# Hybrid mLSTM / Mamba-2 step: pair loop unrolled on TensorE, group norm in two parts, decay exponents on two engines, causal mask in the scores

**Profiler page.** One profiled execution on the slowest core, in us unless ns is written; L12 is line 12 of the kernel. 1 busy time (PEld: TensorE's weight loads), 2 busy tenths in 40 slices (PEclk: granted clock), 3 DMA queues, 4 the chain that ended last, 5 costly groups with the idle time before them and its releaser, 6 DMA issues. The chain is left out here.

```text
span 3175.9 us, 65067 instructions
## 1 busy us (share of the span) xinstructions
PE 3079.1 (97%) x23228; PEld 3019.8 (95%) x23228; DVE 2186.9 (69%) x3616; ACT 1444.4 (45%) x2222; POOL 577.6 (18%) x1144
## 2 busy tenths in 40 slices
PE   7999999999999999998999999998899999999997
PEld 7999999999999999998888988988899999999997
DVE  6666667777547776567888778777677764577754
ACT  5343335444334444444444444444454443444443
POOL 2111112111001111013333333233311100011111
PEclk9999999999999999999999999999999999999998
DMA  6454544444454444454555655655444445544444
GB/s 216 150 193 162 181 171 161 169 160 163 152 177 170 158 168 152 164 195 166 182 191 184 217 179 179 217 180 183 161 165 166 160 156 168 179 159 165 153 164 140
DMA packets 92284, 546.03 MB, mean 172 GB/s; under 512 B 11784, under 2 KB 12624, under 8 KB 45024
## 3 DMA queue, kind: packets, MB, share of 16 engines
q1 hardware_dynamic: 72736, 466.98, 43.4%
q0 software_dynamic: 19392, 76.98, 6.5%
HBM read 510.92 MB, written 32.99 MB: 171 GB/s over the span
## 5 line engine op out<-in xcount | busy, mean ns | idle before, releaser
L431 PE MATMUL ps<-hn_hi,w_hi 128*128 128x288 f32 x4896 | 1466.5, 300 | 27.0 <-DVE w_lo L1122 10.9
L432 PE MATMUL ps<-hn_lo,w_hi 128*128 128x288 f32 x4896 | 1450.8, 296 | 0.0
L433 PE MATMUL ps<-hn_hi,w_lo 128*128 128x288 f32 x4896 | 1446.0, 295 | 0.0
L1122 DVE TENSOR_TENSOR w_lo<-w_raw,w_hi 128x1024 fp32r<-128x1024 f32 x960 | 1125.3, 1183 | 388.5 <-ACT w_hi L752 312.1
L431 PEld LDWEIGHTS ps<-hn_hi,w_hi 128*128 128x128 f32 x4896 | 924.3, 189 | 38.4 <-issue 30.8
L433 PEld LDWEIGHTS ps<-hn_hi,w_lo 128*128 128x128 f32 x4896 | 928.3, 190 | 0.0
L432 PEld LDWEIGHTS ps<-hn_lo,w_hi 128*128 128x128 f32 x4896 | 926.3, 189 | 1.1
L752 ACT ACTIVATE w_hi<-w_raw 128x1024 fp32r<-128x1024 f32 x480 | 507.1, 1056 | 497.8 <-PE ps L433 468.5
L754 ACT ACTIVATE w_hi<-w_raw 128x1024 fp32r<-128x1024 f32 (+1 forms) x480 | 443.9, 925 | 436.9 <-PE ps L433 422.6
L432 PE MATMUL ps<-act_lo,w_hi 128*128 128x288 f32 x1408 | 415.4, 295 | 0.0
L433 PE MATMUL ps<-act_hi,w_lo 128*128 128x288 f32 x1408 | 415.0, 295 | 0.0
(11 more groups left out here) (290 smaller groups left out, 3245.8 us busy)
## 6 DMA issues: line engine op xcount, KB each, us to landing
w_raw<-wf_up_in SPq DMA_DIRECT2D x176, 1024.0 KB, 4.8
w_raw<-wf_down_in SPq DMA_DIRECT2D x128, 704.0 KB, 4.1
w_raw<-wb_in_in SPq DMA_DIRECT2D x80, 1024.0 KB, 4.9
w_raw<-wa_in_in SPq DMA_DIRECT2D x47, 1024.0 KB, 4.8
w_raw<-wb_out_in SPq DMA_DIRECT2D x32, 1024.0 KB, 4.9
w_raw<-wa_out_in SPq DMA_DIRECT2D x16, 1024.0 KB, 4.9
b_sT<-b_sT_in POOLq DMA_DIRECT2D x32, 512.0 KB, 4.9
b_s<-b_s_in POOLq DMA_DIRECT2D x32, 512.0 KB, 4.0
```

The costliest lines, as they stand in the source:

```text
L431: nc.tensor.matmul(out, w_hi[:, s, col], hi[:, t, :], start=first and k == 0, stop=False)
L432: nc.tensor.matmul(out, w_hi[:, s, col], lo[:, t, :], start=False, stop=False)
L433: m = nc.tensor.matmul(out, w_lo[:, s, col], hi[:, t, :], start=False, stop=end)
L1122: TT(w_lo[:, s, cols], w_raw[:, s, cols], w_hi[:, s, cols].bitcast(F32), ALU.subtract).then_inc(w_low, 1)
```

**Old kernel.**

- median of 3 runs: 3179.93 us (3178.86 to 3181.77)
- profiled execution, its own time: 3177.54 us
- its span: 3175.9 us
- mean granted TensorE clock: 0.986 of full
- busy: TensorE / VectorE / ScalarE / GpSimd: 97% / 69% / 45% / 18%
- mean DMA rate: 172 GB/s

**Computes.**

```python
def step(hs, inp):                       # one chunk of 128 tokens, 8 groups x 8 heads
    xc, dtc, Bc, Cc = inp
    acum = jnp.cumsum(dtc * A_gr, axis=1)
    seg = acum[:, :, None] - acum[:, None, :]
    decay = jnp.exp(jnp.where(causal, seg, -jnp.inf))
    cb = jnp.einsum('btgn,bsgn->btsg', Cc, Bc)
    wts = cb[..., None] * decay * dtc[:, None]
    y = jnp.einsum('btsgr,bsgrp->btgrp', wts, xc)
    y = y + jnp.einsum('btgn,bgrpn->btgrp', Cc, hs) * jnp.exp(acum)[..., None]
    ...

def _gated_group_rmsnorm(y, z, w):
    g = y * jax.nn.silu(z)
    g = g.reshape(y.shape[:-1] + (B_GROUPS, B_DINNER // B_GROUPS))
    g = g * lax.rsqrt(jnp.mean(g * g, axis=-1, keepdims=True) + EPS)
    return g.reshape(y.shape) * w
# the normed y then goes through w_out (4096 x 2048); the mLSTM also keeps n_new = decay * n + sum_s w_state * k
```

**Change tried.**

- TensorE's loop over the last four groups is written out (VectorE and ScalarE keep theirs), and so is the first out-projection part after group 7, now in halves of four tiles, the first halves of chunk 0 ahead of the mixing's first part; the last part gives the first halves of two chunks before their second halves.
- The group norm is two functions: the root at the end of slot 9, the four tiles in slot 0 of the next group, after its weight splits; TensorE waits for these tiles one by one.
- Of a pair's two heads, VectorE makes the first's exponents (two operands now, no mask) and ScalarE the second's with Relu; the mask is multiplied into the scores as VectorE takes them out of PSUM, where ScalarE copied them.
- In the mLSTM a column of ones in `a_vt` gives the normaliser, where two one-column matmuls stood.

```diff
@@ TensorE: mLSTM state
-                    mm(ps[:, M3, 0:A_DV], a_kw[:, 0, :], a_vt[:, 0, :], True, False)
-                    mm(ps[:, M3, 0:A_DV], a_kw[:, 1, :], a_vt[:, 1, :], False, True)
-                    mm(ps[:, M3, A_DV:A_DV + 1], a_kw[:, 0, :], ones[:, 0:1], True, False)
-                    mm(ps[:, M3, A_DV:A_DV + 1], a_kw[:, 1, :], ones[:, 0:1], False, True)
+                    mm(ps[:, M3, 0:A_DV + 1], a_kw[:, 0, :], a_vt[:, 0, :], True, False)
+                    mm(ps[:, M3, 0:A_DV + 1], a_kw[:, 1, :], a_vt[:, 1, :], False, True)
@@ TensorE: Mamba groups
                         if j == 1:
                             wait(pe, proj_taken, u.times(10).plus(EA_BIN))
-                            wait(pe, b_glo, u.times(4).plus(-4))
                         if 0 < j < 9:
                             for e in range(2):
                                 wait(pe, res_added, outs.plus(2 * (j - 1) + e - 1))
-                                gemm(c.plus(2 * j), e, *b_out, range(4, 12), at=8 * e, done=e == 1)
+                                gemm(c.plus(2 * j), e, *b_out, range(4, 12), at=8 * e, done=e == 1,
+                                     each=(lambda k: wait(pe, b_glo, u.times(4).plus(-8 + max(k - 3, 0))))
+                                     if j == 1 and e == 0 else None)
...
-            with pe.Fori(0, 2) as i:
-                c, added = Count(C_BIN + 40, (i, C_BTURN)), Count(ED_BIN, (i, KT))
-                b_group(Count(4, (i, 2)), 0, c, Count(3, (i, 2)), outs=added)
-                b_group(Count(5, (i, 2)), 1, c.plus(18), Count(4, (i, 2)), after=added)
-            for j in range(10):
-                if j == 0:
-                    b_mix(Count(7), 1, 0)
+            for i in range(2):
+                c, added = Count(C_BIN + 40 + C_BTURN * i), Count(ED_BIN + KT * i)
+                b_group(Count(4 + 2 * i), 0, c, Count(3 + 2 * i), outs=added)
+                b_group(Count(5 + 2 * i), 1, c.plus(18), Count(4 + 2 * i), after=added)
+            def out_half(c, e, tiles, h, ready=None):
+
+                gemm(c, (N_BIN + 2 * ((c.base - C_BIN) % 2) + e) % 4, *b_out, tiles, h == 0, h == 1, at=8 * e + 4 * h,
+                     done=e == 1 and h == 1, each=ready)
+
+            c, added = Count(C_BIN + 96), Count(ED_BIN + 2 * KT)
+            for e in range(2):
+                wait(pe, res_added, added.plus(e - 3))
+                out_half(c, e, range(4, 8), 0)
+            b_mix(Count(7), 1, 0)
+            for e in range(2):
+                out_half(c, e, range(8, 12), 1, (lambda k: wait(pe, b_glo, 25 + k)) if e == 0 else None)
+            for j in range(1, 10):
                 if j < C_PART:
...
-            out_part(Count(C_BIN + 104), N_BIN, Count(ED_BIN + 3 * KT), *b_out, [0, 1, 2, 3, 12, 13, 14, 15], b_glo,
-                     [28 + max(k - 3, 0) for k in range(8)])
+            c, added = Count(C_BIN + 104), Count(ED_BIN + 3 * KT)
+            for m in range(2):
+                for e in range(2):
+                    wait(pe, res_added, added.plus(2 * m + e - 3))
+                    out_half(c.plus(m), e, range(0, 4), 0)
+            for m in range(2):
+                for e in range(2):
+                    out_half(c.plus(m), e, range(12, 16), 1, (lambda k: wait(pe, b_glo, 29 + k)) if m == e == 0 else None)
+            for m in range(2, C_PART):
+                out_chunk(c.plus(m), N_BIN, m, added.plus(2 * m), *b_out, [0, 1, 2, 3, 12, 13, 14, 15])
@@ ScalarE
-                        A(col[0:w, :, b, :], src[0:w, :, b, :], ACT.Copy)
+                        A(col[0:w, :, b, :], src[0:w, :, b, :], ACT.Copy, scale=-1.0 if n == 0 else 1.0)
...
-                    A(b_cb[:, 0:TP + P], ps[:, M0, 0:TP + P], ACT.Copy)
-                    A(b_cb[0:TS, TP + P:SC], ps[0:TS, M0, TP + P:SC], ACT.Copy)
...
-                    wait(act, b_dlog, u.times(4).plus(k + 1))
+                    wait(act, b_rowsr, n.plus(1))
+                    col = lambda b, w: b_nac[0:w, u.value, b, 2 * k + 1:2 * k + 2]
+                    A(b_dec[:, 1, 0:TP], ps[:, M1, 0:TP], ACT.Relu, bias=col(0, P))
+                    A(b_dec[:, 1, TP:TP + P], ps[:, M1, P:TP], ACT.Relu, bias=col(1, P))
+                    A(b_dec[0:TS, 1, TP + P:SC], ps[0:TS, M1, TP:T], ACT.Relu, bias=col(2, TS)).then_inc(b_drelu, 1)
+                    wait(act, b_drelu, n.plus(1))
+                    wait(act, b_dlog, n.plus(1))
                     A(b_dec[:], b_dec[:], ACT.Exp, scale=-1.0).then_inc(b_dexp, 1)
...
-            def b_group_norm(u, p):
+            def b_norm_root(u):
                 wait(act, b_gvar, u.plus(1))
                 A(b_r[:], b_r[:], ACT.Sqrt).then_inc(b_groot, 1)
+
+            def b_norm_tiles(u, p):
                 for k in range(4):
                     wait(act, b_gn, u.times(4).plus(k + 1))
                     A(b_out_hi[:, b_place(u, p) + k, :], work[:, k % 2, :], ACT.Copy).then_inc(b_ghi, 1)
...
+                    if j == 0 and (u.terms or u.base > 1):
+                        b_norm_tiles(u.plus(-2), p)
                     if not (outs and 0 < j < 9):
                         b_tanh_of(u, j)
@@ VectorE
+            V.memset(a_vt[:, :, A_DV:A_DV + 1], 1.0)
...
+            own.link(TS_(future[:], future[:], 1.0, None, ALU.min))
+            TS_(future[:], future[:], -1.0, 1.0, ALU.mult, ALU.add)
...
+                    TT(b_cb[:, 0:TP + P], ps[:, M0, 0:TP + P], future[:, 0:TP + P], ALU.mult)
+                    TT(b_cb[0:TS, TP + P:SC], ps[0:TS, M0, TP + P:SC], future[0:TS, TP + P:SC], ALU.mult)
...
-                    for e in range(2):
-                        col = lambda b, w: b_nac[0:w, uv, b, 2 * k + e:2 * k + e + 1]
-                        STT(b_dec[:, e, 0:TP], ps[:, M0 + e, 0:TP], col(0, P), future[:, 0:TP], ALU.subtract, ALU.max)
...
-                    m.then_inc(b_dlog, 1)
+                    col = lambda b, w: b_nac[0:w, uv, b, 2 * k:2 * k + 1]
+                    TS_(b_dec[:, 0, 0:TP], ps[:, M0, 0:TP], col(0, P), 0.0, ALU.add, ALU.max)
+                    TS_(b_dec[:, 0, TP:TP + P], ps[:, M0, P:TP], col(1, P), 0.0, ALU.add, ALU.max)
+                    TS_(b_dec[0:TS, 0, TP + P:SC], ps[0:TS, M0, TP:T], col(2, TS), 0.0, ALU.add, ALU.max).then_inc(b_dlog, 1)
...
                     if mixes and j == 0:
                         b_mix(mixed, 1 - p, 1)
+                    if j == 0 and (u.terms or u.base > 1):
+                        b_norm_tiles(u.plus(-2), p)
...
                 else:
-                    b_group_norm(mixed, 1 - p)
+                    b_norm_root(mixed)
```

More of the change, by code:

```diff
@@ L211, in trunk @@
             a_kw = sb("a_kw", [P, 3, P], F32, st)
-            a_vt = sb("a_vt", [P, 3, A_DV], F32, st)
+            a_vt = sb("a_vt", [P, 3, A_DV + 1], F32, st)
             a_k3 = sb("a_k3", [3 * TS, P], F32R, st)
@@ L324, in trunk @@
             "b_glo"))
+        b_drelu = sem("b_drelu")
         b_s_in, b_sT_in, b_s_out, b_sp_out, b_steps, b_xhigh, b_xlow, b_blow = map(sem, (
@@ L724, in _ @@
             b_group(Count(3), 1, Count(C_BIN + 30), Count(2))
-            with pe.Fori(0, 2) as i:
-                c, added = Count(C_BIN + 40, (i, C_BTURN)), Count(ED_BIN, (i, KT))
-                b_group(Count(4, (i, 2)), 0, c, Count(3, (i, 2)), outs=added)
-                b_group(Count(5, (i, 2)), 1, c.plus(18), Count(4, (i, 2)), after=added)
-            for j in range(10):
-                if j == 0:
-                    b_mix(Count(7), 1, 0)
-                if j < C_PART:
[L733 to L736, removed]
@@ new lines, in _ @@
+            c, added = Count(C_BIN + 96), Count(ED_BIN + 2 * KT)
[6 more added lines that the diff above has]
+            for j in range(1, 10):
+                if j < C_PART:
+                    out_chunk(c.plus(j), N_BIN, j, added.plus(2 * j), *b_out, range(4, 12))
+                b_mix(Count(7), 1, j)
@@ L1102, in _ @@
                 b_group(Count(5, (i, 2)), 1, c.plus(18), Count(4, (i, 2)))
+            b_norm_tiles(Count(6), 0)
             for j in range(10):
@@ L1107, in _ @@
                     b_mix(Count(7), 1, j + 1)
-            b_group_norm(Count(7), 1)
+            b_norm_root(Count(7))
+            b_norm_tiles(Count(7), 1)
             out_part(Count(C_BIN + 104), ED_BIN + 3 * KT, 3 * KT, 3)
@@ L1288, in a_mix @@
                     TT(a_k3[2 * TS:3 * TS, :], a_kw[0:TS, 2, :], a_k3[0:TS, :].bitcast(F32), ALU.subtract)
-                    TT(a_v3[TS:2 * TS, :], a_vt[0:TS, 2, :], a_v3[0:TS, :].bitcast(F32), ALU.subtract).then_inc(a_klow, 1)
+                    TT(a_v3[TS:2 * TS, :], a_vt[0:TS, 2, 0:A_DV], a_v3[0:TS, :].bitcast(F32), ALU.subtract).then_inc(a_klow, 1)
                     wait(dve, a_otanh, u.times(2).plus(2))
@@ L1553, in b_mix @@
                     wait(dve, b_yst, n.times(2))
-                    for e in range(2):
-                        col = lambda b, w: b_nac[0:w, uv, b, 2 * k + e:2 * k + e + 1]
```

(9 more changed lines are left out.)

**Predicted.** TensorE, busy 97% of the span, was taken to bound the kernel; savings in waits, clock and matmuls, less 2 us for the mask, summed to about 38 us, taken as 36: 3144 us, range 3128 to 3162.

**Effect.** New time over old: 0.9969, so close to no change.

| | before | after |
|---|---|---|
| median of 8 runs | 3180.05 us | 3171.13 us (3168.05 to 3173.62) |
| profiled execution, its own time | 3177.54 us | 3172.43 us |
| its span | 3175.9 us | 3170.8 us |
| mean granted TensorE clock | 0.986 | 0.983 |
| busy: TensorE / VectorE / ScalarE / GpSimd | 97% / 69% / 45% / 18% | 97% / 68% / 46% / 18% |

The ratio after to before is 0.9969, 95% interval 0.9959 to 0.9979: 8.9 us faster by the medians, where 36 us were forecast. The profiled executions differ by only 5 us, and what follows accounts for those 5 us: the one of before was 2.5 us faster than its median, the one of after 1.3 us slower.

The account below looks back on a forecast made before the run.

Parts of the forecast that it names:

- The loop turn: TensorE's loop over two group pairs, Mamba mixer: writing it out saves the 5.8 us stop and about 3.5 us of clock.
- A pair's exponents on two engines: Mamba mixer: VectorE's three decay operations on one head, 0.8 us sooner; thirteen waits lose some 8 us, clock 3 us.
- The mask on VectorE: Scores of each Mamba group: masking moves some 0.6 us per group to VectorE, costing 2 us.
- The splits ahead of the tiles: Between Mamba groups: making the weight splits ahead of the norm's tiles saves 3 us.
- The variance and the normed outputs: Out-projection: first halves ahead of the variance wait and per-tile waits take most of 6.7 and 6.0 us: 10, clock 3.
- The clock: TensorE in the Mamba mixer: shorter stops also save clock, 3.5 us at the loop, 3 for weights, 3 for outputs.
- The one-column matmuls: mLSTM: two fewer a head, four records in about 0.43 us, saving 3.5 us over eight heads.
- The rival: Theory B of the experiments: each saving is real, but the normed tiles' new place loses it again; no chance given.
- the two longest waits: Decay-weight waits between Mamba groups: stay because norm's tiles still precede the next group's decay; gain taken as 36, not 38.
- the way to a slower kernel named beforehand: ScalarE's 32 pairs: Relu needing another table means two 1.3 us loads each, up to 83 us, about 3,225 us; slower: 0.04.

**Why the prediction failed.**

The forecast was 3144 us, 36 us faster, from a sum of about 38; measured were 3171.13 us, 8.9 us faster. The direction held. The step that failed was to take each of TensorE's waits as a saving of its own. Between two groups TensorE waits for one chain of work on VectorE and ScalarE (the splits of the weights into high and low halves, the four normed tiles of the last group, the inputs, the first pair's exponents), and a wait that is taken away there lets it arrive earlier at the next one: of 21.8 us of waits that vanished between 1,500 and 2,200 us, 5.3 us were won.

- **The loop turn: forecast 9.3 us (a stop of 5.8 and 3.5 of clock).** TensorE's stop did vanish. But with TensorE's loop alone written out the kernel took 3177.73 us, within noise of before (3180.05, or 3179.19 in the runs beside it), and 4.9 us of waits for the weights' low half appeared behind the turn. ScalarE stops at its own turn as well, 2.3 us in the kernel before and 5.0 us in the changed one, where the normed tiles and splits come behind it; TensorE then waited 3.7 us for the first tile. With ScalarE's and VectorE's loops written out too the changed kernel took 3158.88 us, 12.3 us less (10.8 by the ratios to before). The Trainium skill's page "Runtime: NRT & Kernel Launch", section "Instruction fetch mechanics", says that a taken branch whose target is outside the fetched window forces a fetch before execution goes on. The traces are in line with this, as the stops of TensorE (5.8 us) and ScalarE (5.0 us) at the turn are gone once their loops are written out; that a fetch filled them no trace here shows.
- **A pair's exponents on two engines: forecast 8 us of waits and 3 of clock.** A pair's work on VectorE did halve, but TensorE's waits for the pairs' weights grew from 24.1 to 29.7 us over the span. With both heads' exponents on VectorE again the kernel took 3174.37 us, 3.2 us more (4.8 by the ratios), so the sharing gave some 3 to 5 us, if that. The first pair of a group is the end of the chain, and TensorE came to it earlier, because its waits for the inputs just before it (2.7 us in group 2, 3.1 in group 3) were gone: the first pair's wait rose from 1.6 to 4.75 us in group 2 and from 1.55 to 5.9 us in group 3. With the tiles put back ahead of the splits the inputs' waits came back and the first pairs' fell below 1 us there.
- **The mask on VectorE: forecast a loss of 2 us.** Its two products take 0.55 and 0.17 us a group and stand ahead of the first pair. With them left out and the scores copied by ScalarE as before, the first pair's waits of two groups shrank by 0.56 us and of two others by 0.1; at 3167.45 us, 3.7 us less by the medians and 1 by the ratios, the time cannot tell it from nothing.
- **The splits ahead of the tiles: forecast 3 us.** The waits of 3.5 us for the weights' low half went, as forecast, and came back under other names: with the tiles back at the end of the slot before, the kernel took 3171.97 us, 0.8 us more than the changed one (2.9 by the ratios, within noise).
- **The variance and the normed outputs: forecast 10 us and 3 of clock.** The wait of 6.7 us for the variance went, with a stop of 2.2 us in its place, and the last 4.7 us for the outputs shrank to 0.3. But per-tile waits in the earlier groups made 8.9 us for the outputs between 1,500 and 2,200 us where 1.3 had been.
- **The clock: forecast a gain of some 9.5 us inside the terms above.** It did not come. Summed over stretches of 50 us from 1,400 to 2,350 us, the two traced executions lost 32.5 us to half clock before and 40.5 us after; over all runs the mean granted clock was 0.985 to 0.986 before and 0.984 after, an estimated loss of 2 to 5 us. In the traces two waits of 4.5 us grew to 4.9, and the 50 us around them ran at 0.90 where they had run at 0.93.
- **The one-column matmuls: forecast 3.5 us.** Over seven heads their period fell by 2.3 us (first to last head 341.2 us before, 338.9 after), so 2.6 us for eight: right in kind, 0.9 us too large. The one-column matmuls started 0.87 us after the ones ahead of them, and the matmul that now follows those starts 0.96 us after them, so 0.34 of the 0.43 us a head were won; why it starts later is open.

**The main cause** of the small gain is then the chain on VectorE and ScalarE, with ScalarE's stop at its own loop turn in it: TensorE's waits between 1,500 and 2,200 us fell only from 40.4 to 35.1 us although 21.8 us of them had been removed. Leaving out only that chain's four normed tiles in groups 0 to 6, which the change moves but does not shorten, took the kernel to 3137.01 us, 34.1 us less, with 16 us less of waits there. The rival, that the normed tiles' new place gave the gains back, fell when putting them back did not make the kernel faster. The forecast had written that the two longest waits would stay, but charged only 2 us for it. That ScalarE's table would have to be exchanged for the Relu, the way to a slower kernel named beforehand, did not happen: there are as many loads as before. How the missing 27 us divide between the chain, the loop turn and the clock is not shown, as the clock follows the waits.

**What to carry to other kernels.**

Before a wait of the bounding engine is booked as a gain, follow the engine that released it to its next release: if that one has no slack either, the wait only changes its name. A loop is turned by every engine that runs it, so writing it out on one engine alone can be worth nothing, as here. Here what shortened the chain (less work on the releasing engines) paid, and what reordered it did not.

**What the runs showed of the hardware.**

- A stop at a loop turn is an engine's own: TensorE's of 5.8 us in the kernel before went when its loop alone was written out, and ScalarE's of 2.3 us stayed; ScalarE's of 5.0 us in the changed kernel went when its loop and VectorE's were.
- In ScalarE's loop a table load of 1.28 us began only when its activation's operand was there; written out, in group 5, it began 2.1 us ahead of the activation and ended 0.8 us ahead of it. TensorE's wait there was 1.6 us shorter.
- Leaving the mask operand out did not make VectorE's operation faster: 128 x 256 from PSUM took 463 ns with two tensor operands (median), and with one 476 ns in the changed kernel and 463 ns where VectorE makes both heads'. The same block by Relu took 475 ns on ScalarE. The rows, from the tile view of the changed kernel (ns minimum, median, maximum, then first and last start):

```profile
L1586 DVE TENSOR_SCALAR b_dec<-ps,b_nac x32: 461/476/484, 1469.3 to 2243.6; 128x256 f32<-128x256 f32 x32
L1071 ACT ACTIVATE b_dec<-ps,b_nac x32: 469/475/478, 1469.6 to 2244.7; 128x256 f32<-128x256 f32 x32
```
